# A hybrid encoder step: two weight sums of the fast product scheme formed by loads and accumulating transfers

## The chip, the cores and the metric

The kernel runs on one core of a Trainium2 chip. The metric is the time of one execution on the device in microseconds (us). The time before is 2191.19 us, the median of 3 runs (2188.92 to 2194.05).

## What is computed

Two layers of a streaming encoder on 640 tokens (512 of a prompt, 8 streams of 16) with 1024 channels. Each layer has three attention branches and then a gated feed-forward part. All arithmetic is in fp32. The change lies in the feed-forward part:

```python
h2 = _rms(x, p['norm_ffn'])
gt, up = jnp.split(h2 @ p['w_ffn_in'], 2, axis=-1)      # w_ffn_in: 1024 x 5632
x = x + (jax.nn.silu(gt) * up) @ p['w_ffn_out']         # w_ffn_out: 2816 x 1024
```

## The kernel before

**Split products.** To keep fp32 accuracy, each matrix operand is split into a high part (ScalarE copies it to a rounded type, `op_hi`) and a low part (VectorE subtracts the high part from the original, `op_lo`). TensorE then makes three matmuls for a product: high by high, low by high and high by low.

**Units.** The feed-forward part of a layer is a list of 34 units. An input unit `("in", j)` makes one block of 128 gate columns and one block of 128 up columns. An output unit `("out", n)` makes two blocks of 128 output columns from the activations of six input units. After every six input units come four output units (the last four input units go another way). The first two units are computed plainly; the other 32, `FAST`, use a scheme of 7 products for a 2 x 2 block product in place of 8 (`PRODUCTS`, numbered 0 to 6). Of these, 20 are input units with weight blocks of 512 columns and 12 are output units with weight blocks of 384 columns (`fast_width`).

**The operands of a unit.** A unit's weights are two chunks, k = 0 and 1, each with two halves; `weight_part(s, k, second)` is one of these four blocks. They are loaded by SP into four buffers `raw`, so that a buffer is used again two units later. Operands 0, 4 and 5 of the scheme are blocks themselves; the others are sums of blocks, in the four slots of `w_sums`: slot 0 is operand 3, slot 1 operand 1, slot 2 operand 2 and slot 3 operand 6 (`OPERANDS`). GpSimd makes all four sums of unit s, in the order of the slots, once VectorE has made the low part of operand 3 of unit s-1 (slot 0 is free then).

**The order of work around a unit.** The engines walk through the operands in the order 0 to 6. For operand i of unit s+1, ScalarE waits until TensorE has used operand i of unit s (`w_used`), and until its source is there (a chunk landed, or `sums_made`), and writes `op_hi[i]`. VectorE then writes `op_lo[i]` (`operand_lo`, line 2729), in between the additions that take the products of unit s out of PSUM (`summed`, line 2771). TensorE uses them one unit later. All queues run in the order of the program. After an odd input unit, the activations of a pair of input units are combined and split for the output units (`pair_total`, `pair_high`, `pair_low`); GpSimd makes two of these low parts at the end of its turn (line 2163).

**SP's queue.** SP loads the chunks in order. A chunk of unit s+1 goes into the buffer of the same chunk of unit s-1, so before it, in `raw_freed`, SP waits for the low part of operand 4 (chunk k = 0) or operand 5 (chunk k = 1) of unit s-1, and for all four sums of unit s-1:

```python
s, k = divmod(before - C_FF - 2 * FF_PLAIN, 2)
sp.wait_ge(lo_made.sem, lo_made.at(layer, made_by(s, 5 if k else 4)))
own_wait(sp, sp_tick)
sp.wait_ge(sums_made.sem, sums_made.at(layer, SUMS * (s + 1)))
```

Of the kernel before, what the change touches and what calls it, by code (L numbers as in the profile page):

```python
# [31 lines left out]
ALU = mybir.AluOpType  # L32
# [295 lines left out]
def build_program(nc, io):  # L328
    ctx = ExitStack()
    with ctx:  # L330
# [215 lines left out]
        sums_made, part_made = sig("sums_made", SUMS * len(FAST)), sig("part_made", 5 * len(FAST))  # L546
# [137 lines left out]
        def _(sp):  # L684
# [11 lines left out]
            for L in range(DEPTH):  # L696
                def raw_freed(c, layer):
# [10 lines left out]
                    elif C_FF <= before < C_ROWS:  # L708
# [3 lines left out]
                        sp.wait_ge(sums_made.sem, sums_made.at(layer, SUMS * (s + 1)))  # L712
# [890 lines left out]
        def _(act):  # L1603
# [3 lines left out]
            for L in range(DEPTH):  # L1607
# [479 lines left out]
        def _(pool):  # L2087
            pool.memset(mhalf[:, :], -0.5).then_inc(const_made.sem, 1)
            pool.wait_ge(const_made.sem, 1)
            for L in range(DEPTH):  # L2090
# [77 lines left out]
                for s in range(len(FAST)):  # L2168
                    c, width, m = fast_chunk(s), fast_width(s), paired(s - 1) if s else None
                    for u in range(2):  # L2170
                        pool.wait_ge(chunk_landed[raw_slot(c + u)].sem, chunk_landed[raw_slot(c + u)].at(L, 16 * LANDED[c + u]))
                    if s == 0:
                        pool.wait_ge(w_used.sem, w_used.at(L, USED[C_FF + 1]))
                    else:
                        pool.wait_ge(lo_made.sem, lo_made.at(L, made_by(s - 1, 3)))
                    pool.tensor_tensor(w_sums[:, 0, 0:width], weight_part(s, 1, 0), weight_part(s, 1, 1), ALU.add).then_inc(sums_made.sem, 1)
                    pool.drain()
                    pool.tensor_tensor(w_sums[:, 1, 0:width], w_sums[:, 0, 0:width], weight_part(s, 0, 0), ALU.subtract).then_inc(sums_made.sem, 1)
                    pool.drain()
                    pool.tensor_tensor(w_sums[:, 2, 0:width], weight_part(s, 0, 0), weight_part(s, 1, 0), ALU.subtract).then_inc(sums_made.sem, 1)  # L2180
# [5 lines left out]
                    pool.tensor_tensor(w_sums[:, 3, 0:width], weight_part(s, 0, 1), w_sums[:, 1, 0:width], ALU.subtract).then_inc(sums_made.sem, 1)  # L2186
# [9 lines left out]
        def _(dve):  # L2196
# [5 lines left out]
            for L in range(DEPTH):  # L2202
# [512 lines left out]
                def t_sum(dst, a, b):  # L2715

                    dve.tensor_tensor(dst, a, b, ALU.subtract).then_inc(t_made.sem, 1)
                    dve.drain()
# [13 lines left out]
                t_sum(a11, a12, a11)  # L2732
# [253 lines left out]
```

## Time and profile before

| | |
|---|---|
| median of 3 runs | 2191.19 us |
| the profiled execution, its own time | 2190.47 us |
| its span in the trace | 2188.7 us |
| busy: PE, DVE, ACT, POOL | 2094.1, 1642.8, 1074.1, 578.5 us |
| first product of the fast units, layer 0 | at 677.9 us |
| last product of the fast units, layer 1 | at 2157.0 us |

The span is what the profiler saw between the first and last instruction; the execution's own time is a little longer. PE is TensorE, DVE VectorE, ACT ScalarE, POOL GpSimd and SP the engine that issues the loads. A busy share is an average over the whole span, in which attention, projections and the feed-forward part follow each other; the stage of the fast units is read by itself in the rows below.

### The profile page before, as it was taken

The numbers are of one execution on the slowest core, as the hardware profiler recorded it, in microseconds if no ns is written. First come the engines' busy times: TensorE is split into PE (matmuls) and PEld (weight loads), VectorE is DVE, ScalarE is ACT, GpSimd is POOL, SyncE is SP. The second block draws the span as 40 slices with busy tenths as digits, with TensorE's granted clock in tenths as the row PEclk, the third lists the DMA queues.
The fourth block names the chain that finished last, engine by engine and source line by source line (L and its number), as shares of the span: only waits on it lengthen the run. The fifth ranks groups of instructions, "written<-read, shape, count | busy, mean of one in ns | idle before, by whom it ended". The sixth has DMA issues, their size and how long they took to land.

```text
span 2188.7 us, 40099 instructions
## 1 busy us (share of the span) xinstructions
PE 2094.1 (96%) x14428; PEld 1950.3 (89%) x14428; DVE 1642.8 (75%) x3295; ACT 1074.1 (49%) x2379; POOL 578.5 (26%) x427
## 2 busy tenths in 40 slices
PE   8999999999998998999999999999999989989999
PEld 7998868888998898989999987788899978989899
DVE  4467876647669999999745678766575799999995
ACT  4236676566344444444432467665662444444442
POOL 1120020200026454444311200203000354545440
PEclk9999999999999999999999999999999999999999
DMA  5224224142421122222332332241523112212222
GB/s 185 88 90 142 78 93 139 62 143 77 138 93 49 61 85 69 96 70 76 104 102 81 113 113 83 85 146 55 176 76 123 63 58 77 81 60 92 68 94 81
DMA packets 95604, 205.96 MB, mean 94 GB/s; under 512 B 21232, under 2 KB 50544, under 8 KB 95088
## 3 DMA queue, kind: packets, MB, share of 16 engines
q1 hardware_dynamic: 95408, 203.40, 28.3%
q8 instruction: 117, 1.92, 0.4%
q14 instruction: 79, 0.65, 0.1%
HBM read 179.41 MB, written 23.95 MB: 93 GB/s over the span
## 4 chain that ended last, share of the span: by engine, by line
PE 63%; DVE 22%; DVEq 5%; ACT 4%; issue 4%; POOL 1%; DMA 0%; ACTq 0%; SPq 0%
PE ps L1077 14%; DVE op_lo L2729 9%; PE ps L1003 9%; PE ps L1023 7%; PE ps L1089 5%; PE ps L1564 4%; PE ps L1565 4%; PE ps L1566 4%; PE ps L1254 2%; PE ps L1274 2%; PE ps L1150 2%; DVEq L2785 2%; DVE part L2771 1%; DVE a_lo L2757 1%; PE ps L1195 1%
## 5 line engine op out<-in xcount | busy, mean ns | idle before, releaser
L2212 DVE TENSOR_TENSOR w_lo<-raw,w_hi 128x1024 fp32r<-128x1024 f32 (+4 forms) x128 | 145.5, 1136 | 169.4 <-ACT w_hi L1605 164.9
L1077 PE MATMUL ps<-h_hi,w_hi 128*128 128x320 f32 x768 | 246.0, 320 | 0.0
L1077 PE MATMUL ps<-h_hi,w_lo 128*128 128x320 f32 x768 | 237.3, 309 | 0.0
L1077 PE MATMUL ps<-h_lo,w_hi 128*128 128x320 f32 x768 | 237.2, 309 | 0.0
L2157 POOL TENSOR_TENSOR rsq<-ssq,mhalf 128x12 f32<-128x12 f32 (+3 forms) x56 | 117.0, 2089 | 418.5 <-DVE ssq L2324 359.0
L1605 ACT ACTIVATE op_hi<-w_sums 128x512 fp32r<-128x512 f32 (+1 forms) x256 | 148.0, 589 | 155.8 <-PE ps L1566 147.7
L1564 PE MATMUL ps<-th_hi,op_hi 128*128 128x320 f32 x640 | 201.3, 314 | 23.2 <-DVE part L2771 17.7
L1605 ACT ACTIVATE w_hi<-raw 128x1024 fp32r<-128x1024 f32 (+4 forms) x128 | 125.8, 983 | 197.2 <-PE ps L1003 115.1
L2729 DVE TENSOR_TENSOR op_lo<-raw,op_hi 128x512 fp32r<-128x512 f32 (+1 forms) x192 | 208.7, 1088 | 13.9 <-ACT op_hi L1605 13.3
L2729 DVE TENSOR_TENSOR op_lo<-w_sums,op_hi 128x512 fp32r<-128x512 f32 (+1 forms) x256 | 194.7, 762 | 13.7 <-ACT op_hi L1605 0.5
L1566 PE MATMUL ps<-th_hi,op_lo 128*128 128x320 f32 x640 | 199.1, 311 | 0.0
L1565 PE MATMUL ps<-th_lo,op_hi 128*128 128x320 f32 x640 | 199.1, 311 | 0.0
L1564 PE MATMUL ps<-h_hi,op_hi 128*128 128x320 f32 x552 | 174.6, 316 | 16.1 <-DVE op_lo L2729 12.3
L1565 PE MATMUL ps<-h_lo,op_hi 128*128 128x320 f32 x552 | 172.0, 312 | 0.0
L1566 PE MATMUL ps<-h_hi,op_lo 128*128 128x320 f32 x552 | 171.7, 311 | 0.0
L1564 PE MATMUL ps<-a_hi,op_hi 128*128 128x320 f32 x432 | 139.5, 323 | 24.5 <-issue 19.5
L1605 ACT ACTIVATE op_hi<-raw 128x512 fp32r<-128x512 f32 (+1 forms) x192 | 112.5, 587 | 86.9 <-PE ps L1566 86.9
L1077 PEld LDWEIGHTS ps<-h_hi,w_hi 128*128 128x128 f32 x768 | 144.3, 188 | 5.1 <-issue 4.1
L1564 PEld LDWEIGHTS ps<-th_hi,op_hi 128*128 128x128 f32 x640 | 121.1, 189 | 28.9 <-DVE part L2771 23.3
L1077 PEld LDWEIGHTS ps<-h_lo,w_hi 128*128 128x128 f32 x768 | 144.5, 188 | 0.0
L1077 PEld LDWEIGHTS ps<-h_hi,w_lo 128*128 128x128 f32 x768 | 144.1, 188 | 0.0
L1565 PE MATMUL ps<-a_lo,op_hi 128*128 128x320 f32 x432 | 137.9, 319 | 0.0
(411 smaller groups left out, 6135.7 us busy)
## 6 DMA issues: line engine op xcount, KB each, us to landing
raw<-in_weights SPq DMA_DIRECT2D x176, 512.0 KB, 3.5
raw<-in_weights SPq DMA_DIRECT2D x72, 384.0 KB, 3.0
gates<-gst SPq DMA_DIRECT2D x72, 160.0 KB, 1.8
g<-gates SPq DMA_DIRECT2D x12, 960.0 KB, 6.7
ktb<-in_cache_fox_kt SPq DMA_DIRECT2D x16, 384.0 KB, 4.2
vc<-in_cache_fox_v SPq DMA_DIRECT2D x16, 384.0 KB, 3.9
out_y_t<-x_sb SPq DMA_DIRECT2D x12, 320.0 KB, 2.2
raw<-in_weights SPq DMA_DIRECT2D x8, 416.0 KB, 3.0
```

Source lines behind the costliest of these rows:

```text
L1003: mm = pe.matmul(ps[:, bank % 8, 0:width], x_pair[x][:, k0 + kk, t * P:(t + 1) * P], w[:, kk * width:(kk + 1) * width], start=first and kk ...
L1023: mm = pe.matmul(ps[:, bank, 0:part_width(p)], w[:, 512 * kk + j * P:512 * kk + (j + 1) * P], x_pair[x][:, k0 + kk, PARTS[p]], start=first ...
L1077: mm = pe.matmul(ps[:, 5, 0:HALF], w[:, kk * P:(kk + 1) * P], h_pair[x][:, kk, half * HALF:(half + 1) * HALF], start=kk == 0 and n == 0, s ...
L1089: mm = pe.matmul(ps[:, 2 * pair + half, 0:HALF], w[:, (w0 + kk) * P:(w0 + kk + 1) * P], x_pair[x][:, kk, half * HALF:(half + 1) * HALF], s ...
L1150: last = pe.transpose(ps[0:cols, bank, n * P:n * P + rows], src, cst("ident", 0, rows, rows))
L1564: pe.matmul(ps[:, bank, 0:HALF], op_hi[i][:, a], x_hi, start=first and kk == 0, stop=False, skip_group_check=not first)
L1565: pe.matmul(ps[:, bank, 0:HALF], op_hi[i][:, a], x_lo, start=False, stop=False, skip_group_check=not first)
L1566: mm = pe.matmul(ps[:, bank, 0:HALF], op_lo[i][:, a], x_hi, start=False, stop=kk == tiles - 1, skip_group_check=not first)
L1605: return act.activation(dst, src, ACT.Copy, scale=scale)
L2157: pool.tensor_tensor(rsq[:, n % RSLOT, 0:width], ssq[:, n % RSLOT, 0:width], mhalf[:, 0:width], ALU.pow).then_inc(sq_root.sem, 1)
L2212: return dve.tensor_tensor(low[:, 0:width], raw[raw_slot(c)][:, 0:width], high[:, 0:width].bitcast(F32), ALU.subtract)
L2729: dve.tensor_tensor(op_lo[i][:, 0:width], operand_raw(s, i), op_hi[i][:, 0:width].bitcast(F32), ALU.subtract).then_inc(lo_made.sem, 1)
```

## The change

The four sums of a unit get new signs and a new way of being made. Call the four blocks of weights of a unit W(k, half). Before, GpSimd made slot 0 = W(1,0) + W(1,1), slot 1 = slot 0 - W(0,0), slot 2 = W(0,0) - W(1,0) and slot 3 = W(0,1) - slot 1. After, these are slot 0 = W(1,1) + W(1,0), slot 1 = slot 0 + W(0,0), slot 2 = W(0,0) + W(1,0) and slot 3 = slot 1 + W(0,1), all additions. SP loads W(1,1) into slot 0 and W(0,0) into slot 2 straight from DRAM (`begin_sums(s)`, placed in SP's queue behind the second chunk of unit s+1). GpSimd waits for both (`sums_begun`), issues two transfers from `raw` that add W(1,0) to slots 0 and 2 (`accum_op`), waits for both (`sums_first`), and then makes slots 1 and 3 with two adds. The changed signs are made good on VectorE: in the sums of the activations (`t_done`, `pair_total`) and where products are taken out of PSUM (`negated`, and `summed` with a subtraction). There some `tensor_tensor` become `scalar_tensor_tensor` (a factor of -1 and a subtraction), and the addition over three halves of `x_sb` becomes an addition over one and a subtraction over two.

```diff
+                def begin_sums(s):
+
+                    c, width = fast_chunk(s), fast_width(s)
+                    def part_of(k, second):
+                        return io["weights"][L, c + k, :, width * second:width * second + width]
+                    if s:
+                        sp.wait_ge(lo_made.sem, lo_made.at(L, max(made_by(s - 1, i) for i in (1, 2, 3))))
+                        own_wait(sp, sp_tick)
+                        sp.wait_ge(sums_made.sem, sums_made.at(L, 2 * s - 1))
+                    else:
+                        sp.wait_ge(w_used.sem, w_used.at(L, USED[C_FF + 1]))
+                    own_wait(sp, sp_tick)
+                    sp.dma_start(w_sums[:, 0, 0:width], part_of(1, 1)).then_inc(sums_begun.sem, 16)
+                    sp.dma_start(w_sums[:, 2, 0:width], part_of(0, 0)).then_inc(sums_begun.sem, 16)
...
                 for c in (C_FF, C_FF + 1, C_O + 6, C_O + 7, *range(C_FF + 2, CHUNKS)):
                     chunk(c)
+                    s = (c - C_FF) // 2 - FF_PLAIN - 1
+                    if c % 2 and 0 <= s < len(FAST):
+                        begin_sums(s)
...
-                        act.wait_ge(sums_made.sem, sums_made.at(L, SUMS * s + total))
+                        if total in (1, 3):
+                            act.wait_ge(sums_first.sem, sums_first.at(L, 32 * (s + 1)))
+                        else:
+                            act.wait_ge(sums_made.sem, sums_made.at(L, 2 * s + total // 2))
...
-                    for u in range(2):
-                        pool.wait_ge(chunk_landed[raw_slot(c + u)].sem, chunk_landed[raw_slot(c + u)].at(L, 16 * LANDED[c + u]))
-                    if s == 0:
-                        pool.wait_ge(w_used.sem, w_used.at(L, USED[C_FF + 1]))
-                    else:
-                        pool.wait_ge(lo_made.sem, lo_made.at(L, made_by(s - 1, 3)))
-                    pool.tensor_tensor(w_sums[:, 0, 0:width], weight_part(s, 1, 0), weight_part(s, 1, 1), ALU.add).then_inc(sums_made.sem, 1)
+                    pool.wait_ge(chunk_landed[raw_slot(c + 1)].sem, chunk_landed[raw_slot(c + 1)].at(L, 16 * LANDED[c + 1]))
+                    pool.wait_ge(sums_begun.sem, sums_begun.at(L, 32 * (s + 1)))
+                    for at in (0, 2):
+                        pool.dma_start(w_sums[:, at, 0:width], weight_part(s, 1, 0), accum_op=ALU.add).then_inc(sums_first.sem, 16)
+                    pool.wait_ge(chunk_landed[raw_slot(c)].sem, chunk_landed[raw_slot(c)].at(L, 16 * LANDED[c]))
+                    pool.wait_ge(sums_first.sem, sums_first.at(L, 32 * (s + 1)))
+                    pool.tensor_tensor(w_sums[:, 1, 0:width], w_sums[:, 0, 0:width], weight_part(s, 0, 0), ALU.add).then_inc(sums_made.sem, 1)
                     pool.drain()
-                    pool.tensor_tensor(w_sums[:, 1, 0:width], w_sums[:, 0, 0:width], weight_part(s, 0, 0), ALU.subtract).then_inc(sums_made.sem, 1)
-                    pool.drain()
-                    pool.tensor_tensor(w_sums[:, 2, 0:width], weight_part(s, 0, 0), weight_part(s, 1, 0), ALU.subtract).then_inc(sums_made.sem, 1)
...
-                    pool.tensor_tensor(w_sums[:, 3, 0:width], weight_part(s, 0, 1), w_sums[:, 1, 0:width], ALU.subtract).then_inc(sums_made.sem, 1)
+                    pool.tensor_tensor(w_sums[:, 3, 0:width], w_sums[:, 1, 0:width], weight_part(s, 0, 1), ALU.add).then_inc(sums_made.sem, 1)
                     pool.drain()
...
-                    dve.tensor_tensor(dst, a, b, ALU.subtract).then_inc(pair_sum.sem, 1)
+                    if r < 2:
+                        last = dve.tensor_tensor(dst, a, b, ALU.subtract)
+                    else:
+                        last = dve.scalar_tensor_tensor(dst, a, -1.0, b, ALU.mult, ALU.subtract)
+                    last.then_inc(pair_sum.sem, 1)
...
+                    def negated(dst, a, i):
+                        dve.wait_ge(w_used.sem, w_used.at(L, used_by(s, i)))
+                        return dve.scalar_tensor_tensor(dst, a, -1.0, at(i), ALU.mult, ALU.subtract).then_inc(part_made.sem, 1)
...
-                                dve.tensor_tensor(three, three, rows_bcast(part[0][:, :], 3), ALU.add)
+                                dve.tensor_tensor(column[:, second], column[:, second], part[0][:, :], ALU.add)
+                                dve.tensor_tensor(beside_it.rearrange("p (h n) -> p h n", h=2), beside_it.rearrange("p (h n) -> p h n", h=2),
+                                                  rows_bcast(part[0][:, :], 2), ALU.subtract)
```

`raw_freed` waits for `2 * (s + 1)` sums instead of `SUMS * (s + 1)`.

## Rows read from the trace of the kernel before

**Rows 1.** The profile page, part 4: the chain that ended last, by engine.

```profile
PE 63%; DVE 22%; DVEq 5%; ACT 4%; issue 4%; POOL 1%; DMA 0%; ACTq 0%; SPq 0%
```

**Rows 2.** Windows: busy us of each engine, granted clock, DMA share, GB/s.

```profile
682.20:1065.00 382.80, 357.47 (x2341) 350.35 (x2341) 359.28 (x515) 172.16 (x348) 184.12 (x141) 0.98 0.24 77
670.00:680.00 10.00, 3.71 (x18) 3.42 (x17) 10.00 (x8) 3.95 (x7) 6.93 (x3) 0.72 0.04 9
907.00:909.00 2.00, 2.00 (x16) 2.00 (x15) 2.00 (x4) 1.54 (x3) 1.43 (x2) 1.00 0.87 264
```

**Rows 3.** Timeline of DVE: start, us, line, tiles, [idle before <-releaser].

```profile
906.09 1.25 DVE L2729 TENSOR_TENSOR op_lo<-raw,op_hi 128x384 fp32r<-128x384 f32 x1
...
908.84 0.68 DVE L2729 TENSOR_TENSOR op_lo<-raw,op_hi 128x512 fp32r<-128x512 f32 x1
...
911.78 0.69 DVE L2729 TENSOR_TENSOR op_lo<-w_sums,op_hi 128x512 fp32r<-128x512 f32 x1
...
915.15 1.71 DVE L2729 TENSOR_TENSOR op_lo<-raw,op_hi 128x512 fp32r<-128x512 f32 x1
...
917.17 1.38 DVE L2729 TENSOR_TENSOR op_lo<-raw,op_hi 128x512 fp32r<-128x512 f32 x1
```

**Rows 4.** Timeline of POOL, the same unit.

```profile
904.07 1.29 POOL L2176 TENSOR_TENSOR w_sums<-raw 128x512 f32<-128x512 f32 x1 [3.92 <-DVE op_lo L2729]
905.51 1.41 POOL L2178 TENSOR_TENSOR w_sums<-w_sums,raw 128x512 f32<-128x512 f32 x1 [0.16 <-issue]
...
909.00 1.69 POOL L2186 TENSOR_TENSOR w_sums<-raw,w_sums 128x512 f32<-128x512 f32 x1 [0.49 <-DVE op_lo L2729]
```

**Rows 5.** Timeline of ACT, the same unit.

```profile
908.42 0.63 ACT L1605 ACTIVATE op_hi<-w_sums 128x512 fp32r<-128x512 f32 x1 [0.42 <-PE ps L1566]
```

**Rows 6.** Timeline of PE, the same unit.

```profile
917.42 0.31 PE L1564 MATMUL ps<-th_hi,op_hi 128*128 128x320 f32 x1
```

**Rows 7.** Timeline of SP's DMA queue.

```profile
907.50 0.33 SPq L721 DMA_DIRECT2D raw<-in_weights  x1
```

**Rows 8.** DMA issues, window 905.5 to 907: KB each, us to landing.

```profile
raw<-in_weights SPq DMA_DIRECT2D x1, 512.0 KB, 3.4
```

**Rows 9.** DMA issues, window 907 to 909.

```profile
raw<-in_weights SPq DMA_DIRECT2D x1, 512.0 KB, 4.3
```

**Rows 10.** The page, part 6: DMA issues, KB each, median us to landing.

```profile
raw<-in_weights SPq DMA_DIRECT2D x72, 384.0 KB, 3.0
gates<-gst SPq DMA_DIRECT2D x72, 160.0 KB, 1.8
...
ktb<-in_cache_fox_kt SPq DMA_DIRECT2D x16, 384.0 KB, 4.2
```

**Rows 11.** Timeline of DVE, a unit without and one with a pair.

```profile
798.40 1.21 DVE L2729 TENSOR_TENSOR op_lo<-w_sums,op_hi 128x512 fp32r<-128x512 f32 x1
...
805.23 1.78 DVE L2729 TENSOR_TENSOR op_lo<-raw,op_hi 128x512 fp32r<-128x512 f32 x1
...
811.62 1.02 DVE L2729 TENSOR_TENSOR op_lo<-w_sums,op_hi 128x512 fp32r<-128x512 f32 x1
812.56 0.48 DVE L2757 TENSOR_TENSOR a_lo<-ff_act,a_hi 128x320 fp32r<-128x320 f32 x1
...
817.81 1.78 DVE L2729 TENSOR_TENSOR op_lo<-raw,op_hi 128x512 fp32r<-128x512 f32 x1
819.51 3.07 DVE L2757 TENSOR_TENSOR a_lo<-ff_act,a_hi 128x320 fp32r<-128x320 f32 x2
...
823.48 0.69 DVE L2729 TENSOR_TENSOR op_lo<-raw,op_hi 128x512 fp32r<-128x512 f32 x1
```

**Rows 12.** Timeline of DVE, operand 5 of the first unit.

```profile
680.57 1.61 DVE L2729 TENSOR_TENSOR op_lo<-raw,op_hi 128x512 fp32r<-128x512 f32 x1
```

**Rows 13.** Timeline of DVE, operand 5 of the last unit.

```profile
1064.32 0.69 DVE L2729 TENSOR_TENSOR op_lo<-raw,op_hi 128x512 fp32r<-128x512 f32 x1
```

**Rows 14.** Timeline of DVE, a scalar_tensor_tensor.

```profile
653.43 0.61 DVE L2259 SCALAR_TENSOR_TENSOR hx<-x_sb,norm_gain,ps 128x384 f32<-128x384 f32 x1
```

More of the change, by code:

```diff
@@ L711, in raw_freed @@
                         own_wait(sp, sp_tick)
-                        sp.wait_ge(sums_made.sem, sums_made.at(layer, SUMS * (s + 1)))
+                        sp.wait_ge(sums_made.sem, sums_made.at(layer, 2 * (s + 1)))
                     else:
@@ L2731, in _ @@
                 dve.drain()
-                t_sum(a11, a12, a11)
-                t_sum(t_second[:, :, :], a22, a11)
-                t_sum(a21, a21, t_second[:, :, :])
+                t_done(dve.tensor_tensor(a11, a11, a12, ALU.subtract))
+                t_done(dve.scalar_tensor_tensor(t_second[:, :, :], a22, -1.0, a11, ALU.mult, ALU.subtract))
+                t_done(dve.scalar_tensor_tensor(a21, t_second[:, :, :], -1.0, a21, ALU.mult, ALU.subtract))
                 t_lo(2, 2, t_second[:, :, :])
@@ L2786, in _ @@
                             if kind == "out":
-                                three = x_sb[:, n, second]
-                                three = bass.AP(tensor=three.tensor, offset=three.offset, ap=[list(three.ap[0]), [HALF, 3], [1, HALF]])
-                                dve.tensor_tensor(three, three, rows_bcast(part[0][:, :], 3), ALU.add)
+                                dve.tensor_tensor(column[:, second], column[:, second], part[0][:, :], ALU.add)
+                                dve.tensor_tensor(beside_it.rearrange("p (h n) -> p h n", h=2), beside_it.rearrange("p (h n) -> p h n", h=2),
+                                                  rows_bcast(part[0][:, :], 2), ALU.subtract)
                                 dve.drain()
                         if i == 2 and kind == "in":
-                            summed(part[1][:, :], part[0][:, :], 2)
+                            negated(part[1][:, :], part[0][:, :], 2)
                             dve.drain()
                         if i == 3 and kind == "in":
-                            summed(part[1][:, :], part[1][:, :], 3)
+                            summed(part[1][:, :], part[1][:, :], 3, ALU.subtract)
                         if i in (2, 3) and kind == "out":
-                            summed(beside_it[:, second], beside_it[:, second], i)
+                            summed(beside_it[:, second], beside_it[:, second], i, ALU.subtract)
                             dve.drain()
@@ L2802, in _ @@
                         if i == 5 and kind == "in":
-                            summed(part[2][:, :], part[0][:, :], 5)
+                            negated(part[2][:, :], part[0][:, :], 5)
                             half_at, taken = j - FF_PLAIN + 1, min(2 * (j // 2), PAIRED)
@@ L2810, in _ @@
                         if i == 5 and kind == "out":
-                            summed(beside_it[:, first], beside_it[:, first], 5)
+                            summed(beside_it[:, first], beside_it[:, first], 5, ALU.subtract)
                         if i == 6 and kind == "in":
```

15 lines of the change are left out of this document (8 added, 7 removed).

## The prediction

> **What bounds the kernel now.** I read the page's chain first, then the windows, then one unit of the feed-forward engine by engine, then the DMA issues. The chain gives TensorE 63% and VectorE 22% of the span [rows 1], which says little of one stage, so I went to the stage that the diff touches: the 32 fast units of a layer. I measure it by one repeated event, the low part of operand 5 (call it lo5), which also frees a weight buffer. It ends at 682.18 us for unit 0 [rows 12] and at 1065.01 for unit 31 [rows 13]: 382.8 us for 31 intervals, 12.35 us each. In that stretch TensorE is busy 357.5 us and VectorE 359.3 [rows 2]: two engines, both about 93% busy, neither with much room. TensorE idles 25.3 us per layer, and that is all that this stage could give back.
>
> The reader should see in one unit where the weight sums stand. GpSimd begins the first sum at 904.07, ends the second at 906.92, and the fourth ends at 910.69 [rows 4]. ScalarE takes the second sum at 908.42 (its high part is free then) [rows 5], VectorE makes operand 1's low part at 911.78 to 912.47 [rows 3], TensorE uses it at 917.42 [rows 6]. So the second sum is ready 1.5 us before ScalarE can take it, and 4.2 us before it would hold up VectorE (911.78 less 0.63). GpSimd costs something else: a low part of 512 columns takes 0.68 us alone and 1.71 or 1.38 beside its adds [rows 3].
>
> **The change, part by part.** It removes two of GpSimd's four adds per unit. It adds per unit two loads on SP's queue, a wait for both, two accumulating transfers on GpSimd's queue, a wait for both, and only then the add that makes the second sum. What matters is where the first load stands: behind the chunk of the unit after, which waits for lo5 of the unit before. So lo1 of unit s (operand 1's low part, from the second sum) now hangs on lo5 of unit s-1:
>
> lo5(s-1) -> chunk load issued -> two loads land -> two accumulating transfers land -> add -> high part -> lo1(s) -> the unit's other low parts -> lo5(s) -> ...
>
> This is a closed loop, once per unit. Before, lo5 to lo1 takes 907.34 to 912.47, 5.1 us [rows 3], and it is VectorE's own work. I size the new one for a 512-column unit (20 of 32) and a 384-column unit (12 of 32).
>
> First, lo5 to loads landed. SP issued the chunk 0.16 us after lo5 (907.50) [rows 7]; the one ahead of it landed after 3.4 us [rows 8], it after 4.3, queued behind the other [rows 9]. The two new loads follow it, 0.52 MB at the 264 GB/s of this stretch [rows 2]: 2.0 us. 0.16 + 4.3 + 2.0 = 6.5. At 384 columns, with 3.0 us for a chunk [rows 10] and 0.8 of queueing: 0.16 + 3.8 + 1.5 = 5.5. Bounds: the loads pass the chunk (0.16 and two issues of 0.33, then 3.3 or 2.7 for the pair as below): 4.1 and 3.5; or nothing overlaps: 0.16 + 4.3 + 3.3 = 7.8, and 6.8.
>
> Second, the accumulating transfers. No row shows a transfer issued by GpSimd, nor one that accumulates. Below: like a plain transfer of 256 KB, between 160 KB in 1.8 and 384 KB in 3.0 [rows 10], 2.3, and 1.0 more for the second one's bytes: 3.3 (192 KB: 2.7). Above: two in series, each as slow as the slowest 384 KB row, 4.2 [rows 10]: 8.4 (6.3). I take the case where the bytes count twice, since an accumulation reads its target too: 512 KB in 3.4 [rows 8] and 2.0 more for the second: 5.4 (384 KB in 3.0 and 1.5: 4.5).
>
> The Trainium skill (DMA: Bandwidth & Descriptors, Anatomy of one DMA) puts a transfer issued from GpSimd at about 2.0 us plus its bytes at 436 GB/s, an estimate of 2.6 us for 256 KB and 3.2 for the pair. By that rule the forecast would be about 2540. No row of this kernel can test it.
>
> Third, from there to lo1: add 1.41 [rows 4], high part 0.63 [rows 5], low part 0.69 [rows 3], and 0.3 for the signals between (0.16 of idle before such an add [rows 4]): 3.0. At 384 columns, estimated from the widths: 2.5.
>
> Lo5 to lo1 is therefore 6.5 + 5.4 + 3.0 = 14.9 us, and 12.5. VectorE and ScalarE run their queues in order, so while they wait for the sum, operands 2 to 6, the pair operands, and on GpSimd the pair low parts stand behind it; SP's next chunks stand behind the loop as well. TensorE has one product and then nothing.
>
> Fourth, lo1 to lo5, VectorE's work after the wait. After an output unit: 912.47 to 918.55, 6.1 us, less 1.03 and 0.70 that the low parts lost beside GpSimd [rows 3], plus about 0.4 for the adds that stay: 4.7. After an input unit without a pair: 799.61 to 807.01, 7.4 [rows 11], less 1.1 for the last low part and about 0.9 for shorter blocks between: 5.4. With a pair: 812.64 to 824.17, 11.5, less 1.1 (1.78 against 0.68) and 2.1 (two pair low parts in 3.07 against 0.48 each) [rows 11]: 8.3.
>
> Sum per layer over the 31 intervals: 19 x 14.9 + 12 x 12.5 = 433.1; 12 x 4.7 + 10 x 5.4 + 9 x 8.3 = 185.1; together 618.2, that is 19.9 per unit instead of 12.35. Less 382.8: +235.4 us, twice: +471.
>
> What is priced at nothing: the signs. A scalar_tensor_tensor of 384 columns takes 0.61 us [rows 14], so the 320-column ones cost at most 0.1 more than the adds they replace; the wide add on x_sb becomes two. All of that runs in time where VectorE now waits; with that cover gone it is below 0.3 us in a unit, under 20 us in all. The two removed adds no longer block VectorE (about 1 us in each unit); that is in the fourth term. Unit 0 starts from an early point: at most 2 us.
>
> The profiled execution took 2190.5 us (the median of the runs is 2191.2, so it stands for them): 2190.5 + 471 = about 2660.
>
> **The rivals.**
>
> A, the transfers are quick: 3.3 and 2.7 for the pair. Lo5 to lo1 is 12.8 and 10.7, the layer 556.7, the time 2190.5 + 2 x 173.9 = 2538. For it: the DMA engines are 24% busy in the stage [rows 2]. Against: the added read of the target. If the loads passed the chunk too, 2399.
>
> B, they are slow: 8.4 and 6.3. Lo5 to lo1 is 17.9 and 14.3, the layer 696.8, the time 2818; with the slow first term too, 2899. For it: GpSimd has to form both transfers itself, one after the other.
>
> C, TensorE's clock. With waits of several us in each unit it may be granted less. The row of 670 to 680 us shows it: 3.7 us busy of 10, granted clock 0.72, between the two levels of 1.2 and 2.4 GHz [rows 2]. If it stayed at 1.2 GHz, the layer would need 2 x 357.5 = 715 us of TensorE, more than the loop's 618, and the time would be 2855. Against: at 2.4 GHz a unit's products leave about 7 us of slack under 19.9, so a slow start of each burst is hidden. The Trainium skill (TensorE: Matmul & The Clock Gate, The HAM clock gate) says that the clock is halved after idling and comes back under load; by it C would hold only if the bursts stayed slow.
>
> D, faster: the chain is hidden and only the removed adds count. Then at most TensorE's idle time comes back, 25.3 us per layer: 2140. It decides where lo5 to lo1 falls below 12.35 - 185.1 / 31 = 6.4 us. Of that, 3.0 is the add and the splits and 1.2 the issues, which leaves 2.2 for two transfers in series, where the shortest single one takes 1.8 [rows 10]. I see only one way: that the loads are issued a unit earlier than I read the order.
>
> **How the numbers follow.** The forecast's case has 0.68, its own range 2540 to 2800. A has 0.10, B 0.11, C 0.04, D 0.04, no change within 0.2% (what a measurement of this kernel can tell from none) 0.01, and 0.02 is for more than 2900. The range 2460 to 2860 leaves out D, no change, the top and a part of B and of A's lower end. Faster 0.04, same 0.01, slower 0.95.
>
> **What would show it.** In the changed profile: intervals of lo5 near 20 us; VectorE idle before lo1, waiting for ScalarE's high part, that one waiting for GpSimd's add, and that for a DMA; the two accumulating transfers landing some 5 us after the loads; low parts mostly at 0.69 and 0.56 us; TensorE near 58% busy in the stage and idle 5 to 8 us once per unit; the stages outside unchanged. It is wrong if the loads land before lo5 plus 3 us, or if the transfers take a time outside 3.3 to 8.4.

## The result, and the profile after

The changed kernel takes 2785.08 us (median of 4 runs, 2781.04 to 2790.51) against 2191.08 us for the kernel before on the same chip: ratio 1.271 (95% interval 1.268 to 1.274), 594 us more. The forecast was 2660 us in a range of 2460 to 2860. The profiled execution spans 2788.7 us.

The first 600 us are as before (TensorE busy 583.94 us against 583.59). The loss is in the fast units. From the low part of operand 5 of unit 0 (lo5) to that of unit 31 a layer now takes 682.5 and 679.7 us, before 382.8 and 381.5. That is 598 us for both layers, of the 600 us between the two profiled executions, so practically all of the loss.

The same stretch of layer 0 in the windows view (columns as in [rows 2]):

```profile
679.70:1362.20 682.50, 420.38 (x2333) 412.26 (x2333) 304.29 (x527) 165.56 (x347) 146.06 (x142) 0.78 0.33 87
```

TensorE makes the same matmuls as in [rows 2], and is idle for 262 us instead of 25. Its granted clock is 0.78 instead of 0.98, and they take 420 us instead of 357. VectorE is busy 304 us, 55 less than before, and GpSimd 146, 38 less: both have less to do, and the stage is 300 us longer.

The chain of the page's part 4, which answers to [rows 1]:

```profile
PE 47%; DMA 17%; DVE 11%; issue 10%; ACT 4%; DVEq 3%; POOLq 3%; POOL 3%; SPq 2%; ACTq 0%
```

DMA went from 0% to 17%. "Issue" went from 4% to 10%: time in which an engine waits for nothing that the profile can name. The waits over the whole span (what waits <- for what: us in total, times, longest) show the same loop as three nearly equal sums, and a fourth that the forecast did not have:

```profile
POOL w_sums L2195 <- DMA w_sums<-in_weights: 674.3, 64, 13.1
ACT op_hi L1624 <- POOL w_sums L2198: 670.7, 64, 13.1
DVE op_lo L2748 <- ACT op_hi L1624: 659.5, 155, 12.4
...
POOL w_sums L2195 <- issue: 168.6, 64, 4.3
```

GpSimd waits for the two loads once per unit (64 times), ScalarE for GpSimd's add, VectorE for ScalarE. The fourth line is GpSimd idle between its two transfers. One turn of the loop, from the timeline of SP's queue:

```profile
1034.43 1.80 SPq L722 DMA_DIRECT2D raw<-in_weights  x2
1036.41 0.33 SPq L736 DMA_DIRECT2D w_sums<-in_weights  x1
1036.79 0.43 SPq L737 DMA_DIRECT2D w_sums<-in_weights  x1
```

and of GpSimd and VectorE:

```profile
1041.04 0.89 POOL L2195 DMA_DIRECT2D w_sums<-raw  x1 [10.15 <-DMA w_sums<-in_weights]
1044.33 0.89 POOL L2195 DMA_DIRECT2D w_sums<-raw  x1 [2.40 <-issue]
1047.46 0.98 POOL L2198 TENSOR_TENSOR w_sums<-w_sums,raw 128x384 f32<-128x384 f32 x1 [2.25 <-DMA w_sums<-raw]
1048.74 1.00 POOL L2205 TENSOR_TENSOR w_sums<-w_sums,raw 128x384 f32<-128x384 f32 x1 [0.29 <-issue]
```
```profile
1035.19 0.56 DVE L2748 TENSOR_TENSOR op_lo<-raw,op_hi 128x384 fp32r<-128x384 f32 x1
...
1049.04 1.11 DVE L2748 TENSOR_TENSOR op_lo<-w_sums,op_hi 128x384 fp32r<-128x384 f32 x1 [7.12 <-ACT op_hi L1624]
```

Lo5 of the unit before ends at 1035.75; the loads are issued behind the second chunk until 1037.2; they have landed at 1040.5; the transfers are issued at 1041.04 and, this is what I had not foreseen, 1044.33; the add, the high part and lo1 end at 1050.15. Between the two issues GpSimd is idle for 2.40 us with "issue" as its releaser: no semaphore that the trace has holds it. But it ends with the first transfer. The DMA issues of the window 1041 to 1041.9 (KB each, us to landing):

```profile
w_sums<-raw POOLq DMA_DIRECT2D x1, 192.0 KB, 3.0
```

It lands at 1044.07, 0.26 us before the second is issued, and the same 0.26 us stands between landing and issue in all 64 pairs of the run.

The DMA issues (page, part 6) give the new rows that the forecast had to bound:

```profile
w_sums<-in_weights SPq DMA_DIRECT2D x80, 256.0 KB, 4.0
w_sums<-raw POOLq DMA_DIRECT2D x80, 256.0 KB, 3.3
w_sums<-in_weights SPq DMA_DIRECT2D x48, 192.0 KB, 3.6
w_sums<-raw POOLq DMA_DIRECT2D x48, 192.0 KB, 3.0
```

Means over the 31 turns of each layer (us), by the parts of the forecast:

| part | 512 columns, layers 0 / 1 | forecast | 384 columns | forecast |
|---|---|---|---|---|
| lo5 to the first transfer issued | 6.31 / 6.13 | 6.5 | 5.44 / 5.63 | 5.5 |
| both transfers, issue to the add | 7.13 / 7.06 | 5.4 | 6.43 / 6.39 | 4.5 |
| of it, from the first issue to the second | 3.71 / 3.64 | | 3.31 / 3.27 | |
| add to lo1 | 3.36 / 3.37 | 3.0 | 2.68 / 2.69 | 2.5 |
| lo5 to lo1 | 16.80 / 16.56 | 14.9 | 14.55 / 14.70 | 12.5 |
| lo1 to lo5, all 31 turns | 188.7 / 188.5 | 185.1 | | |

### The profile page after: what moved, and what is told of

Its sections match the earlier page's. It is cut to its first block, busy times and chain, and to the rows that moved or that the text cites. A ratio compares the mean times of both kernels' runs of the same rounds, so it can differ in the third digit from the quotient of the medians.

```text
span 2788.7 us, 40377 instructions
## 1 busy us (share of the span) xinstructions
PE 2218.7 (80%) x14428; PEld 2073.3 (74%) x14428; DVE 1525.7 (55%) x3319; ACT 1061.3 (38%) x2379; POOL 487.1 (17%) x427
## 4 chain that ended last, share of the span: by engine, by line
PE 47%; DMA 17%; DVE 11%; issue 10%; ACT 4%; DVEq 3%; POOLq 3%; POOL 3%; SPq 2%; ACTq 0%
PE ps L1096 11%; DMA w_sums<-in_weights 10%; DMA w_sums<-raw 7%; PE ps L1022 7%; PE ps L1042 6%; DVE op_lo L2748 5%; PE ps L1108 4%; POOLq L2199 3%; PE ps L1583 2%; POOL w_sums L2195 2%; ACT op_hi L1624 2%; PE ps L1585 2%; PE ps L1584 2%; PE ps L1273 2%; PE ps L1293 1%
## 5 line engine op out<-in xcount | busy, mean ns | idle before, releaser
L1583 PE MATMUL ps<-th_hi,op_hi 128*128 128x320 f32 x640 | 228.8, 358 | 319.9 <-DVE part L2798 299.2
L1583 PEld LDWEIGHTS ps<-th_hi,op_hi 128*128 128x128 f32 x640 | 140.9, 220 | 329.9 <-DVE part L2798 308.7
L2195 POOL DMA_DIRECT2D w_sums<-raw x128 | 113.1, 884 | 842.8 <-DMA w_sums<-in_weights 674.3
L1583 PEld LDWEIGHTS ps<-a_hi,op_hi 128*128 128x128 f32 x432 | 92.4, 214 | 210.6 <-DVE x_sb L2794 210.6
L1584 PE MATMUL ps<-th_lo,op_hi 128*128 128x320 f32 x640 | 222.4, 348 | 0.0
L1585 PE MATMUL ps<-th_hi,op_lo 128*128 128x320 f32 x640 | 222.4, 347 | 0.0
L1583 PE MATMUL ps<-h_hi,op_hi 128*128 128x320 f32 x552 | 195.7, 355 | 16.0 <-ACT sg L1624 16.0
L1584 PE MATMUL ps<-h_lo,op_hi 128*128 128x320 f32 x552 | 192.2, 348 | 0.0
L1585 PE MATMUL ps<-h_hi,op_lo 128*128 128x320 f32 x552 | 189.8, 344 | 0.0
L2748 DVE TENSOR_TENSOR op_lo<-raw,op_hi 128x512 fp32r<-128x512 f32 (+1 forms) x192 | 122.3, 638 | 53.8 <-ACT op_hi L1624 51.4
```

Of the source, the lines that this page charges most:

```text
L1583: pe.matmul(ps[:, bank, 0:HALF], op_hi[i][:, a], x_hi, start=first and kk == 0, stop=False, skip_group_check=not first)
L1584: pe.matmul(ps[:, bank, 0:HALF], op_hi[i][:, a], x_lo, start=False, stop=False, skip_group_check=not first)
L1585: mm = pe.matmul(ps[:, bank, 0:HALF], op_lo[i][:, a], x_hi, start=False, stop=kk == tiles - 1, skip_group_check=not first)
L2195: pool.dma_start(w_sums[:, at, 0:width], weight_part(s, 1, 0), accum_op=ALU.add).then_inc(sums_first.sem, 16)
L2748: dve.tensor_tensor(op_lo[i][:, 0:width], operand_raw(s, i), op_hi[i][:, 0:width].bitcast(F32), ALU.subtract).then_inc(lo_made.sem, 1)
```

## The experiments

Twelve kernels were run. Each has its own runs of the kernel before beside it (medians 2189.5 to 2190.0 us). They first settle what costs the 594 us, and then what a version without the cost would look like.

**The signs alone.** The kernel before with the new signs; all four sums are additions on GpSimd, nothing is loaded twice.

```diff
-                    pool.tensor_tensor(w_sums[:, 2, 0:width], weight_part(s, 0, 0), weight_part(s, 1, 0), ALU.subtract).then_inc(sums_made.sem, 1)
+                    pool.tensor_tensor(w_sums[:, 2, 0:width], weight_part(s, 0, 0), weight_part(s, 1, 0), ALU.add).then_inc(sums_made.sem, 1)
```

> Only the new signs: GpSimd makes all four sums with adds, in the old order and after the old waits; no added load, no accumulating transfer. My theory (all of the 594 us come from the closed loop through the transfers) expects the time of before within 0.5%, 2180 to 2202 us: the scalar_tensor_tensor forms cost at most 0.1 us each and there are some 150 of them, and the wide add on x_sb becomes two. Rival S (the signs carry a real part of the loss, since VectorE is about 93% busy in the stage): 2215 us or more.

2190.81 us (11 runs, 2189.19 to 2196.57), ratio 1.0008 (0.9999 to 1.0017). A layer's stage takes 382.9 and 383.0 us. The signs cost nothing that these runs can tell from none (by the interval at most 0.17%, 4 us), even where VectorE is 93% busy. The forecast's "under 20 us" was a safe bound and the value is near zero.

**The loads without the transfers.** Both loads stay where the change has them; GpSimd adds W(1,0) to slots 0 and 2 itself.

```diff
-                    for at in (0, 2):
-                        pool.dma_start(w_sums[:, at, 0:width], weight_part(s, 1, 0), accum_op=ALU.add).then_inc(sums_first.sem, 16)
+                    pool.tensor_tensor(w_sums[:, 0, 0:width], w_sums[:, 0, 0:width], weight_part(s, 1, 0), ALU.add).then_inc(sums_made.sem, 1)
...
+                    pool.tensor_tensor(w_sums[:, 2, 0:width], w_sums[:, 2, 0:width], weight_part(s, 1, 0), ALU.add).then_inc(sums_made.sem, 1)
```

> The two loads stay where the change put them, behind the second chunk of the next unit; the two accumulating transfers become two adds of GpSimd in place. My theory: the time from loads landed to the start of the add for slot 1 falls from 7.1 us (512 columns) and 6.4 (384) to one add, 1.4 and 1.1. 19 x 5.7 + 12 x 5.3 = 172 us per layer, 344 in all, so 2440 us (2400 to 2480): the loads alone keep the loop closed and cost about 250 us over before. Rival L (the loads were hidden and only the accumulating transfers cost): within 20 us of before.

2431.5 us (2428.82 to 2434.18), ratio 1.1105. The place of the loads alone closes the loop and costs 242 us: lo5 to lo1 is 10.8 us at 512 columns and 9.1 at 384. GpSimd's rows:

```profile
902.73 1.29 POOL L2191 TENSOR_TENSOR w_sums<-w_sums,raw 128x512 f32<-128x512 f32 x1 [8.19 <-DMA w_sums<-in_weights]
904.18 1.30 POOL L2194 TENSOR_TENSOR w_sums<-w_sums,raw 128x512 f32<-128x512 f32 x1 [0.16 <-issue]
```

The add that forms slot 0 takes 1.29 us, where the two transfers need 7.1. So of the 594 us some 240 are the loads' place and some 350 what the transfers take more than the add. The two parts are a sum here, since both lie in the same loop.

**The space for GpSimd's descriptors.** The 2.40 us of "issue" between the transfers asked for a cause. The kernel is built with a reserve for GpSimd's transfers (`dynamic_dma_scratch_size`) of 512 bytes, and its buffers begin above it. This variant has 704, and the buffers moved up by the same 192 bytes.

```diff
-        top = [704]
+        top = [896]
...
-    nc = bacc.Bacc("TRN2", target_bir_lowering=False, num_devices=1, dynamic_dma_scratch_size=512)
+    nc = bacc.Bacc("TRN2", target_bir_lowering=False, num_devices=1, dynamic_dma_scratch_size=704)
```

> As the change, with the descriptor space of GpSimd's transfers raised from 512 to 704 bytes per partition; nothing else. In the change the second accumulating transfer is issued 3.7 us (512 columns) or 3.3 (384) after the first, which is about when the first lands (3.3 and 3.0). Theory R: the descriptors of both do not fit together, so GpSimd holds the second until the first is done. Then the second is issued some 1 to 1.5 us after the first, the pair takes 5.0 us instead of 7.1 and 4.5 instead of 6.4, and the time is 2785 - 2 x (19 x 2.1 + 12 x 1.9) = 2660 us (2630 to 2700). Rival G (GpSimd needs these 3.3 to 3.7 us to form one transfer, whatever the space): 2785 us, unchanged.

2660.57 us (2660.16 to 2663.64), ratio 1.2155. GpSimd's rows now read:

```profile
1006.66 1.78 POOL L2195 DMA_DIRECT2D w_sums<-raw  x2 [10.56 <-DMA w_sums<-in_weights]
1011.05 0.99 POOL L2198 TENSOR_TENSOR w_sums<-w_sums,raw 128x384 f32<-128x384 f32 x1 [2.60 <-DMA w_sums<-raw]
```

The two transfers stand in one group of 1.78 us; the second is issued 0.6 us after the first instead of 3.3 to 3.7, and the pair takes 5.1 to 5.2 us and 4.4. One number of the build, which is not in the change at all, is worth 125 us. With it the kernel takes what was forecast, since the forecast had the transfers overlap (5.4 and 4.5). No run moved the buffers and kept the 512 bytes, so the two are not separated by a run. What speaks for the room is the moment of the issue: with 512 bytes the second transfer is issued 0.26 us after the first has landed, in each of the 64 pairs of the changed kernel and of two other variants with 512 bytes (TensorE kept busy, and the loads earlier; both below), however long the first takes; with 704 it is issued before the first has landed in every pair.

The Trainium skill (DMA: Bandwidth & Descriptors, SWDGE vs HWDGE vs iDMA) says what is kept there: GpSimd's software writes descriptors in pairs, one to read the source and one to write the target, into rings in a part of SBUF set aside for them. These runs agree that the size of this part matters, by 125 us.

**TensorE's clock.** To tell rival C from a side effect, TensorE gets 56 matmuls of 192 columns ahead of product 5, into a bank that is free then, once the addition of product 1 is made. They keep it busy in the wait; their results are not used.

```diff
+                        if i == 5:
+                            pe.wait_ge(part_made.sem, part_made.at(L, 5 * s + 1))
+                            for _ in range(FILL_MM):
+                                pe.matmul(ps[:, product_bank(s, 1), HALF:HALF + 192], h_hi[:, 0, 0:P], h_hi[:, 0, 0:192], start=True, stop=True, skip_group_check=True)
```

> As the change, with 56 matmuls of 192 columns that nobody reads on TensorE in each fast unit, ahead of product 5, where TensorE idles about 7 us per unit. They last about 5 us at full clock, so they fit in the idle time. Theory C (the lowered clock lies on the loop: after the sum's wait, product 5 stands between VectorE's addition and operand 5's low part, at 0.27 us per matmul instead of 0.147): the granted clock in the stage rises from 0.78 to 0.95 or more, the time from low part 1 to low part 5 falls by 0.5 to 1.3 us per unit, and the time by 30 to 80 us, to 2705 to 2755. Rival N (the clock is hidden behind VectorE's own work): the clock rises and the time stays within 10 us of 2785.

2810.28 us (2802.97 to 2813.99), ratio 1.2827: 25 us more than the changed kernel. The window of the same stretch:

```profile
679.70:1362.20 682.50, 584.04 (x4054) 576.78 (x4053) 298.63 (x522) 164.03 (x345) 146.80 (x142) 0.92 0.33 86
```

The granted clock of the stretch rose from 0.78 to 0.92, and lo1 to lo5 became shorter by 0.2 to 0.5 us (6.26 and 5.98 at 512 columns against 6.51 and 6.50). But lo5 to lo1 grew by 0.3 to 0.6, and the whole got slower, which neither theory had. The run bounds the clock from one side only: between lo1 and lo5 itself the granted clock rose from 0.52 to 0.57 to no more than 0.71 to 0.81, so it gave back only a part. An estimate for the rest: nine matmuls of a product stand on the loop there at 0.27 us instead of the 0.15 of the kernel before, 1.1 us in a turn. The 9 turns of a layer with a pair do not shrink in this run (8.6 us from lo1 to lo5 in both), which leaves 22 turns, some 48 us for both layers. So the low clock is mainly an effect of the wait, and by this estimate about a twelfth of the 594 us. Why lo5 to lo1 grew was not tried.

**The loads earlier.** Both loads go into SP's queue ahead of the chunks of the next unit, so that they no longer stand behind lo5 and the chunk.

```diff
                 for c in (C_FF, C_FF + 1, C_O + 6, C_O + 7, *range(C_FF + 2, CHUNKS)):
-                    chunk(c)
                     s = (c - C_FF) // 2 - FF_PLAIN - 1
-                    if c % 2 and 0 <= s < len(FAST):
+                    if c % 2 == 0 and 0 <= s < len(FAST):
                         begin_sums(s)
+                    chunk(c)
```

> As the change, but the two loads stand ahead of both chunks of the next unit in SP's queue, so they wait for low part 3 of the unit before and not for low part 5, and queue behind nothing. My theory: they land some 3.9 us after low part 3, which is 3.3 to 4 us before low part 5, so the first term of the loop falls from 6.2 us (512 columns) and 5.5 (384) to between 0 and 1, while the transfers may lose about 1 us to the chunks that now run beside them. 31 units then take 147 to 178 us less per layer: 2430 to 2500 us. Rival P (the place in the queue does not matter, since the loads would be held by something else, such as the DMA engines or GpSimd's own turn): above 2700 us.

2594.45 us (2592.61 to 2596.28), ratio 1.1843. It gives back 191 us, less than expected. The first part fell as it should, from 6.1 to 6.3 us to 1.2 to 1.3. But the transfers went from 7.1 us to 8.7 and 8.9, and the second was issued 5.2 and 5.4 us after the first. What was won at the front of the loop was partly lost behind it. That left two questions: is it the descriptor space again, or the chunk loads, which now run beside the transfers?

**Earlier, with the space.** The same with 704 bytes of descriptors.

> Early loads and the larger descriptor space together. If the two act on different terms of one closed loop, their gains add: 2430 to 2500 less the 124 us that the larger space gave alone, 2300 to 2380 us, still above before because the transfers (about 5 us), the add and the splits (3.4) remain on the loop. Rival (the loop opens once it is short enough, and VectorE bounds the stage again with fewer blocks from GpSimd): 2140 to 2180 us.

2445.51 us (2443.97 to 2447.7), ratio 1.1167. The issues are 0.6 us apart again, but the pair takes 6.5 us and 5.3 (5.1 in layer 1), where it took 5.1 and 4.4 with nothing beside it. The space is 149 us, and 1.4 us a unit remains. The time lies above the 2300 to 2380 expected, which was reckoned from the 2430 to 2500 of the variant before; from what that one measured (2594 less 124) it would be 2470. SP's rows show what runs beside it:

```profile
898.34 0.33 SPq L736 DMA_DIRECT2D w_sums<-in_weights  x1
898.72 0.43 SPq L737 DMA_DIRECT2D w_sums<-in_weights  x1
900.03 2.71 SPq L722 DMA_DIRECT2D raw<-in_weights  x2
```

**Chunks held back.** Now SP waits, ahead of the next chunks, until the transfers have landed.

```diff
                     sp.dma_start(w_sums[:, 2, 0:width], part_of(0, 0)).then_inc(sums_begun.sem, 16)
+                    sp.wait_ge(sums_first.sem, sums_first.at(L, 32 * (s + 1)))
+                    own_wait(sp, sp_tick)
```

> As early_ring (2445 us), but SP holds the two chunk loads of the next unit until the accumulating transfers have landed. In early_ring the transfers take 6.5 us (512 columns) and 5.3 (384) from issue to the add, against 5.1 and 4.4 in ring. Theory M (they share the DMA engines with the chunk loads that early issue put beside them): held back, the pair falls to 5.1 and 4.4 again, 19 x 1.4 + 12 x 0.9 = 37 us per layer, 2370 us (2350 to 2395). Rival: the pair stays at 6.5 and 5.3, and the time stays at 2445 or above, since the chunks come later.

2367.32 us (2365.11 to 2371.09), ratio 1.0815. The pair takes 5.1 us and 4.4 in layer 0 (10.2 and 8.8 from lo5 to lo1) and 5.3 and 4.4 in layer 1, and the medians of a transfer fell with it. First the variant without, then the one with the hold (KB each, us from issue to landing):

```profile
w_sums<-raw POOLq DMA_DIRECT2D x80, 256.0 KB, 5.2
```
```profile
w_sums<-raw POOLq DMA_DIRECT2D x80, 256.0 KB, 4.3
```

So loads that are issued later make the kernel 78 us faster. What stays, 178 us above before, is the bare chain: load, pair of transfers, add. Slot 1 can't be ready before slot 0 is.

**One transfer in place of two.** Of the two sums only slot 2 (operand 2) is needed late. Here GpSimd makes slots 0, 1 and 3 as before (with the new signs), and only slot 2 comes by an early load and one transfer, issued behind the first two adds.

```diff
+                    pool.wait_ge(sums_begun.sem, sums_begun.at(L, 16 * (s + 1)))
+                    pool.dma_start(w_sums[:, 2, 0:width], weight_part(s, 1, 0), accum_op=ALU.add).then_inc(sums_first.sem, 16)
                     pool.drain()
-                    pool.tensor_tensor(w_sums[:, 2, 0:width], weight_part(s, 0, 0), weight_part(s, 1, 0), ALU.subtract).then_inc(sums_made.sem, 1)
```

> Only slot 2 is made by a load and an accumulating transfer, issued after low part 2 of the unit before and ahead of the chunks; slots 0, 1 and 3 are GpSimd's adds as before, with the new signs. The transfers of slot 2 need about 3.3 + 0.9 + 3.3 us from low part 2, or from GpSimd's second add if that is later; the high part of operand 2 is wanted about 9 us after low part 2. My theory: the chain is nearly hidden, one of GpSimd's four adds no longer blocks VectorE, and the time is 2165 to 2200 us, at or just below before. Rival W (the transfer, issued only after the two adds, is late by 1 to 3 us in each unit): 2230 to 2350 us.

2213.13 us (2208.65 to 2213.87), ratio 1.0098 (1.0082 to 1.0114). The loop is gone, but the time lies between the two ranges expected: VectorE waits 73.3 us in the span for high parts, against 13.8 in the kernel before. GpSimd's rows have a hole behind the transfer, 6 us in this unit (the median of the 64 units is 3.5):

```profile
908.43 0.88 POOL L2201 DMA_DIRECT2D w_sums<-raw  x1
915.41 1.26 POOL L2208 TENSOR_TENSOR w_sums<-w_sums,raw 128x512 f32<-128x512 f32 x1 [6.10 <-issue]
```

Behind the transfer stands `pool.drain()`, as it stood behind the adds before. The transfer of this unit takes 6.8 us to land (DMA issues, window 908 to 909.5), which is at 915.23:

```profile
w_sums<-raw POOLq DMA_DIRECT2D x1, 256.0 KB, 6.8
```

The next add starts 0.18 us later, and so it does in 63 of the 64 units.

**Without the drain.** In the place of the two drains GpSimd waits for the signals of its own adds, which is all that the order needs.

```diff
-                    pool.drain()
+                    pool.wait_ge(sums_made.sem, sums_made.at(L, 3 * s + 1))
...
-                    pool.drain()
+                    pool.wait_ge(sums_made.sem, sums_made.at(L, 3 * s + 2))
```

> As one (2213 us), with GpSimd's drains around its adds replaced by waits for the add's own signal. In one, GpSimd stands idle some 6 us between the transfer and the add for slot 3. Theory D (a drain behind a transfer waits until the transfer has landed): the gap falls below 2 us, the add for slot 3 comes before the transfer lands, and the time changes little, 2205 to 2215 us, because slot 3 is wanted late. Rival: the gap stays at 6 us, since GpSimd itself is busy with the transfer.

2189.8 us (10 runs, 2183.97 to 2192.48), ratio 0.9994 (0.9984 to 1.0005).

```profile
912.84 0.91 POOL L2201 DMA_DIRECT2D w_sums<-raw  x1
914.60 1.60 POOL L2208 TENSOR_TENSOR w_sums<-w_sums,raw 128x512 f32<-128x512 f32 x1 [0.85 <-DVE op_lo L2751]
```

The hole fell from 6.10 us to 0.85 (the median from 3.5 to 0.9), and its releaser now has a name. The next add now starts before the transfer has landed in all 64 units, so the drain had held it until then. The kernel became 23 us faster, more than expected. VectorE is busy 339.4 us in the stage instead of 359.3, the gain that the change was after; but it spends it waiting for operand 2:

```profile
DVE op_lo L2751 <- ACT op_hi L1623: 57.7, 56, 4.0
```

against 13.8 us in the kernel before.

**The transfer ahead of the adds.** Operand 2 is late, so the transfer goes to the front of GpSimd's turn (with the waits in place of the drains).

```diff
+                    pool.wait_ge(sums_begun.sem, sums_begun.at(L, 16 * (s + 1)))
+                    pool.dma_start(w_sums[:, 2, 0:width], weight_part(s, 1, 0), accum_op=ALU.add).then_inc(sums_first.sem, 16)
                     if s == 0:
                         pool.wait_ge(w_used.sem, w_used.at(L, USED[C_FF + 1]))
```

> As one_nodrain, with the accumulating transfer of slot 2 issued ahead of GpSimd's first two adds, as soon as its load has landed. It is issued about 1 us earlier relative to low part 2 of the unit before, but still runs beside the chunk loads. Expected: VectorE's waits for operand 2 (2 to 3.6 us in units without a pair in one) shrink by about 1 us, 2185 to 2205 us. If waiting for the load holds up the first add, slots 0 and 1 come late instead and the time is 2215 us or more.

2214.74 us (2210.73 to 2218.51), ratio 1.0119. VectorE's wait fell to 36.3 us. But GpSimd now stands before the transfer until the load for slot 2 has landed, and its first adds stand behind it: that load lands 1.5 us after the low part of operand 3 of the unit before, and the first add starts 2.7 us after that low part instead of 0.35 (means at 512 columns).

```profile
907.64 0.89 POOL L2194 DMA_DIRECT2D w_sums<-raw  x1 [5.95 <-DMA w_sums<-in_weights]
908.25 1.60 POOL L2199 TENSOR_TENSOR w_sums<-raw 128x512 f32<-128x512 f32 x1
```

Operand 1, from the second add, is late instead: lo5 to lo1 is 6.7 us and 6.4 (4.8 in the variant before this one).

**The same, chunks held.** As above, with SP's hold.

> As one_first, with SP holding the chunk loads of the next unit until the transfer has landed (chunks have several us to spare). If the transfer alone takes 3.3 us, operand 2's sum is ready about 7.2 us after low part 2 of the unit before and is wanted after 9, so VectorE waits for nothing new and loses one block per unit: 2160 to 2190 us, at or below before. Rival: the chunks, held 4 us, come late for the first add of the next unit, and the time is 2200 to 2260.

2208.15 us (2207.62 to 2211.98), ratio 1.009. 7 us better, but missed: the transfer takes 3.3 us from issue to landing (mean at 512 columns, 6.1 without the hold), yet the wait for the load at the head of the queue stays. The first add still starts 2.7 us after low part 3, and lo5 to lo1 is 6.3 to 6.6 us. So it is not the held chunks that make this one slow, as the rival had it.

**The transfer behind the adds, chunks held.** The last run joins what had worked: the order with the transfer behind two adds, no drain, and SP's hold.

> The variant with slot 2 alone by a load and an accumulating transfer, with waits on GpSimd's own signal for the drains, and SP holding the next chunks until that transfer has landed. If the chunks beside it are what makes operand 2 late, the wait of VectorE for it (1.0 to 4.0 us in units without a pair) shrinks by about 1 us in some 20 units of a layer: 2165 to 2185. If it is the place of the transfer behind two adds in GpSimd's queue, nothing changes: 2187 to 2195. If the held chunks come too late for their own unit, it is slower: over 2200. I take the second, about 2188.

2168.53 us (4 runs, 2167.8 to 2171.17) against 2189.95 (7 runs, 2188.07 to 2191.63): ratio 0.9907 (0.989 to 0.9923). It is 21 us faster than the kernel before, and the only one of the twelve that is faster. The theory that I had thought less likely, that the chunks beside the transfer make operand 2 late, was right. The transfer's medians and VectorE's wait, first without the hold:

```profile
w_sums<-raw POOLq DMA_DIRECT2D x40, 256.0 KB, 4.2
...
w_sums<-raw POOLq DMA_DIRECT2D x24, 192.0 KB, 5.3
```

and with it:

```profile
w_sums<-raw POOLq DMA_DIRECT2D x40, 256.0 KB, 3.3
...
w_sums<-raw POOLq DMA_DIRECT2D x24, 192.0 KB, 3.0
```
```profile
DVE op_lo L2753 <- ACT op_hi L1625: 27.9, 47, 2.2
```

The wait fell from 57.7 us to 27.9 in the span. The hold has its price too: GpSimd's first add waits for the chunk, and lo5 to lo1 rose from 4.8 us to 6.0 at 512 columns, but lo1 to lo5 fell from 8.0 us to 6.9 in layer 0. A layer's stage takes 374.9 and 370.9 us, 18.5 less than before in the two layers, so most of the 21. What each of its three parts (one transfer, no drain, the hold) would give by itself on the kernel before was not run; that the first two together give nothing is shown by the variant without the hold.

## Why the prediction was right

**The loop.** It is there as predicted: lo5, load, transfers, add, high part, lo1, once per unit. The chain is not hidden (D fell), and the loads did not land before lo5 plus 3 us. TensorE is busy 62% of the stage and not 58%, since the forecast counted its matmuls at the clock of before. The experiment with the loads alone confirms that their place behind the chunk closes it, without any transfer.

**First term, lo5 to loads landed.** 6.5 and 5.5 forecast, 5.6 to 5.8 and 4.9 to 5.1 measured. Another 0.53 us pass between the landing and the first transfer's issue, which the forecast had at nothing; the two errors nearly cancel in the table's 6.1 to 6.3 and 5.4 to 5.6.

**Second term, the transfers: mis-sized.** 5.4 and 4.5 forecast; 7.1 and 6.4 measured. I had the second transfer overlap the first with one issue's distance. That is what happens with 704 bytes of descriptor space (5.1 to 5.2 and 4.4); with the 512 of this kernel the second is issued 3.3 to 3.7 us later. In layer 0 this term is 19 x 1.73 + 12 x 1.93 = 56 us of the 64 by which the layer's 682.5 exceeds the 618.2 forecast. Rival B (8.4 and 6.3) had the right side with "one after the other" (at 384 columns even the size), and the time lies between the forecast and B's 2818, nearer to B. The gap between the transfers is not GpSimd's work of forming them, as B had it: the record of one is 0.89 us, and the rest is idle until the first has landed.

By the Trainium skill (DMA: Bandwidth & Descriptors, Anatomy of one DMA) the pair would take 3.2 us, an estimate from its figures. Even the undisturbed pair needs 5.1, so here the measurement decides against that rule for accumulating transfers. Counting the bytes twice came within 0.3 us of it.

**Third term, to lo1.** 3.0 and 2.5 forecast, 3.4 and 2.7 measured: lo1 takes 1.11 us, not 0.56, in the row at 1049.04, beside GpSimd's last add (from 1048.74). I had taken it at its time alone. This is 9 us per layer.

**Fourth term, lo1 to lo5.** 185.1 forecast, 188.7 and 188.5 measured: after an output unit 4.5 us against 4.7, after an input unit without a pair 5.7 against 5.4, with a pair 8.6 against 8.3. The total is right, but the way is not quite what I read. TensorE's product 5 waits for VectorE's addition of product 2, which stands right behind lo1, then it runs, and ScalarE can take high part 5 only after it. The chain's rows of the turn before (start, us, what):

```profile
1030.19 1.11 DVE op_lo L2748
1031.31 0.41 DVEq L2825
1031.72 0.04 issue
1031.76 0.64 PE ps L1583
1032.40 0.27 PE ps L1584
...
1034.26 0.28 PE ps L1585
...
1034.63 0.54 ACT op_hi L1624
...
1035.19 0.57 DVE op_lo L2748
```

Here TensorE's nine matmuls at 0.27 us lie on the loop for 2.8 us. The forecast had said that VectorE's own work fills this stretch and that a slow burst is hidden; in the turn shown, which follows an output unit, that is false. Such turns still came out 0.2 us shorter than forecast, and the 3.6 us per layer above it lie in the turns after input units. That the total came so near is in part luck: it holds a cost of the low clock that the forecast had at nothing. In the variant with the early loads, the space and the held chunks, where the clock of this stretch is 0.70 to 0.80 instead of 0.52 to 0.57, the same 31 turns take 171.0 and 175.4 us.

**The clock (C).** The forecast gave it 0.04, and it is not what bounds the stage: its granted clock is 0.78, TensorE is still idle 262 us of it, and keeping TensorE busy gave nothing back in the whole. But between lo1 and lo5 the clock is 0.52 to 0.57, near the lower level, and by the estimate above it carries some 48 us. The forecast's reason was too simple, by the paragraph above, and by its own numbers the slack is not 7 us but 19.9 less 11.5, 8.4.

**The signs.** Nothing, as priced.

Together, layer 0: 56 + 9 + 3.6, less 4.3 for the first term, is 64.3 us over the forecast; with 61.5 in layer 1 that is 126 us, and 2661 + 126 = 2787, where the profiled execution took 2790.5 and the median is 2785. So the loop and its parts were forecast rightly, and 126 of 594 us are terms that were too small. That the variant with 704 bytes hits 2660 is in part luck: in its layer 0 the first two terms are 6 us each below the forecast, and the last two 11 and 3 above it.

## What to carry to other kernels

Before a sum is moved from an engine to transfers, find the turn of the ring that it closes: what must be free before its load can be issued, and what stands ahead of it in that queue. A load, a pair of accumulating transfers and an add took 2.9, 5.1 and 1.3 us one after the other where two adds took 2.7, so here it paid only for an operand that is wanted late; and then look at what runs beside it (a hold of other loads gave 21 us) and at each drain behind it. Where an engine is idle and the profile says only "issue", suspect a resource that has no semaphore (descriptor space, a drain), and change that one thing.

## What the runs showed of the hardware that was not expected

- With 512 bytes reserved for descriptors, a second transfer issued by GpSimd waits for the first: it is issued 3.3 to 3.7 us behind it, 0.26 us after it has landed in every pair. With 704 bytes it is issued 0.6 us behind it. The buffers moved with the reserve, so that it is the room alone is argued from these moments and not shown by a run of its own.
- A drain of GpSimd behind a transfer waits until the transfer is through: the next add starts 0.18 us after the landing. In one unit that is 6.10 us of idle time, and 0.85 with a wait on the add's own signal instead (medians 3.5 and 0.9).
- Accumulating transfers suffer from other loads: a pair of 256 KB took 5.1 us alone and 6.5 beside two chunk loads (8.7 to 8.9 against 7.1 with the small space); a single one 3.3 us against 4.2, and one of 192 KB 3.0 against 5.3.
- The record of an issued transfer is 0.87 to 0.91 us on GpSimd, but the next record begins 0.6 us after it began (907.64 and 908.25 above), so it takes about half of the time of the 1.29 us add of 512 columns that it replaces. GpSimd's busy time in the stage fell from 184.1 us to 168.4 with one transfer per unit, VectorE's from 359.3 to 339.4.
